# A state-space scan by single heads instead of pairs, and another order of the work ahead of it

**Trace summary.** How to read it: one execution, slowest core, us unless ns; L and a number is a source line. 1 busy time by engine, 2 the same in 40 slices (tenths; PEclk the granted TensorE clock), 3 DMA queues, 4 the chain that set the end, 5 groups by cost and what they waited for, 6 DMA issues and landing times.

```text
span 2032.8 us, 23317 instructions
## 1 busy us (share of the span) xinstructions
PE 1943.8 (96%) x9168; PEld 1577.3 (78%) x9168; DVE 1103.3 (54%) x1337; ACT 786.1 (39%) x1014; POOL 179.4 (9%) x128
## 2 busy tenths in 40 slices
PE   6889999999999997999999999899999999999996
PEld 4666788877788886888888888788777888888885
DVE  6775352245435899854555533543566645555434
ACT  5433342245423654452322322543564623223223
POOL 4500000000001454120000000200000200000001
PEclk9899999999999999999999999999899999999998
DMA  9211223211132112112232233232002122322321
GB/s 382 69 57 51 95 83 103 103 54 48 66 103 83 63 63 93 63 63 85 101 103 84 102 105 112 74 101 96 12 1 73 63 88 98 103 86 99 110 97 63
DMA packets 26443, 177.72 MB, mean 87 GB/s; under 512 B 2817, under 2 KB 4993, under 8 KB 5890
## 3 DMA queue, kind: packets, MB, share of 16 engines
q1 hardware_dynamic: 24784, 167.24, 23.9%
q10 hardware_dynamic: 1586, 9.44, 1.2%
HBM read 174.58 MB, written 2.10 MB: 87 GB/s over the span
## 4 chain that ended last, share of the span: by engine, by line
PE 81%; DVE 9%; ACT 5%; issue 3%; DMA 1%; POOL 0%; DVEq 0%; ACTq 0%
PE PS L556 22%; PE PS L558 22%; PE PS L557 22%; DVE PS L2082 3%; PE PS L1048 2%; PE PS L1058 2%; PE PS L624 1%; PE PS L623 1%; PE PS L622 1%; DMA RAW<-w 1%; PE PS L917 1%; PE PS L898 1%; ACT X L1457 1%; DVE XC L1741 1%; DVE WL L1647 1%
## 5 line engine op out<-in xcount | busy, mean ns | idle before, releaser
L556 PE MATMUL PS<-H,WH 128*128 128x512 f32 (+1 forms) x1616 | 626.0, 387 | 37.3 <-DVE XC L1741 12.7
L557 PE MATMUL PS<-L,WH 128*128 128x512 f32 (+1 forms) x1616 | 618.0, 382 | 0.0
L558 PE MATMUL PS<-H,WL 128*128 128x512 f32 (+1 forms) x1616 | 618.0, 382 | 0.0
L1647 DVE TENSOR_TENSOR WL<-RAW,WH 128x2048 fp32r<-128x2048 f32 x136 | 315.1, 2317 | 268.7 <-ACT WH L1088 264.4
L556 PEld LDWEIGHTS PS<-H,WH 128*128 128x128 f32 x1616 | 306.0, 189 | 105.6 <-issue 24.9
L1088 ACT ACTIVATE WH<-RAW 128x2048 fp32r<-128x2048 f32 x144 | 274.6, 1908 | 220.2 <-PE PS L558 182.4
L558 PEld LDWEIGHTS PS<-H,WL 128*128 128x128 f32 x1616 | 305.7, 189 | 59.3
L557 PEld LDWEIGHTS PS<-L,WH 128*128 128x128 f32 x1616 | 306.0, 189 | 57.7 <-issue 0.8
L442 POOL TENSOR_TENSOR L<-X,H 128x512 fp32r<-128x512 f32 x32 | 44.7, 1404 | 1339.8 <-ACT H L1459 761.2
L1528 ACT ACTIVATE TT<-TT 128x512 f32<-128x512 f32 x44 | 27.8, 632 | 310.4 <-DVE TT L2311 310.4
L556 PE MATMUL PS<-FH,WH 128*128 128x512 f32 (+1 forms) x376 | 142.8, 380 | 0.0
(11 more groups left out here) (346 smaller groups left out, 2643.1 us busy)
## 6 DMA issues: line engine op xcount, KB each, us to landing
RAW<-w SPq DMA_DIRECT2D x148, 1024.0 KB, 4.9
ADA<-w_ada ACTq DMA_DIRECT2D x4, 1024.0 KB, 24.1
ADA<-w_ada SPq DMA_DIRECT2D x4, 1024.0 KB, 22.6
GA<-w_gate SPq DMA_DIRECT2D x1, 4096.0 KB, 19.5
PWR<-w_ple ACTq DMA_DIRECT2D x2, 1024.0 KB, 4.9
out<-X SPq DMA_DIRECT2D x8, 256.0 KB, 2.1
X<-x_t SPq DMA_DIRECT2D x2, 512.0 KB, 6.3
X<-x_t ACTq DMA_DIRECT2D x2, 512.0 KB, 7.3
```

The lines of the kernel that those rows point to most:

```text
L556: nc.tensor.matmul(ps, wh, xh, start=start, stop=False, skip_group_check=skip)
L557: nc.tensor.matmul(ps, wh, xl, start=False, stop=False, skip_group_check=skip)
L558: return nc.tensor.matmul(ps, wl, xh, start=False, stop=stop, skip_group_check=skip)
L1647: v.tensor_tensor(WL[:, p], RAW[:, p], WH[:, p].bitcast(F32), ALU.subtract).then_inc(w_lo, 1)
```

**Timings so far.**

| what | value |
|---|---|
| time, median of 3 runs (lowest, highest) | 2034.61 us (2033.58, 2035.96) |
| the profiled execution's own time, and its span | 2034.61 us, 2032.8 us |
| TensorE matmul busy | 1943.8 us, 96% of the span |
| VectorE busy | 1103.3 us, 54% |
| ScalarE busy | 786.1 us, 39% |
| GpSimd busy | 179.4 us, 9% |
| mean granted TensorE clock | 0.986 of full speed |
| TensorE's share of the chain that ended last | 81% |

**Reference program.**

```python
xbc = silu(causal_depthwise_conv(xbc, conv_w, conv_b))
xs, bm, cm = split(xbc)                       # 1024, 128, 128 channels
dt = softplus(dt_raw + dt_bias)
a = dt * -exp(a_log)
a_cs = cumsum(a within each chunk of 128)
lmat = exp(where(tril, a_cs[l] - a_cs[s], -inf))      # per head and chunk
cb = einsum("bclgn,bcsgn->bgcls", cc, bc)             # per group and chunk
y_diag = einsum("bgrcls,bcsgrp->bclgrp", cb * lmat, xs * dt)
decay_states = exp(a_cs[last] - a_cs)
states = einsum("bclgn,bgrcl,bclgrp->bcgrpn", bc, decay_states, xs * dt)
...
y = y_diag + (c, earlier states, exp(a_cs)) + d_skip * xs
...
# the rest: forgetting attention, gates, output projection; then a second block
# (convolution module, gated feed-forward, stick-breaking attention, feed-forward)
```

**Modification.** The work around the q slots is put in another order, and the scan goes by single heads:

- The running sums (a matmul over the decay steps) move from the middle of xbc slot 4 to the middle of slot 3, and the transposes of CST from behind the first q step to ahead of slot 4. Slot 4 is followed by q steps 0 to 4 without anything between.
- On VectorE split_lo of slot 4 moves from the middle of the step-size chain to behind it, the convolution of slot 2 behind the running sums, split_lo of slot 5 behind that convolution. On ScalarE the gate sums are cut into two halves and moved around.
- cb is made group by group, the first group one step earlier; ScalarE waits for each group by itself.
- MT holds two heads instead of four. TensorE's order for a head is seg of the next head, one q step, y of this head. In y the seven products of one head go one after the other, where before the products of two heads, which write the upper and the lower 64 partitions of a bank, took turns. VectorE's subtraction of head h waits for y of head h - 2.

```diff
--- before.py
+++ after.py
@@ -193,7 +193,7 @@
         SELE = at("SELE", 192, [P, HPG, P], F32R)
         BTOK = at("BTOK", A + 74, [P, NT, P])
         CBM = at("CBM", A + 76, [P, 2, T])
-        MT = at("MT", A + 80, [P, 4, T])
+        MT = at("MT", A + 80, [P, 2, T])
         SU = at("SU", A + 84, [P, T])
         UT, ET, W1, T0, T1, LN1, DT = (at(n, A + 86 + 0.625 * k, [P, NT, SMALL])
                                        for k, n in enumerate(("UT", "ET", "W1", "T0", "T1", "LN1", "DT")))
@@ -744,13 +744,12 @@
                                  skip_group_check=True).then_inc(cs_ps, 1)
 
             slot(Step(2), "xbc", (hl, hl), midway=step_rows)
-            slot(Step(3), "xbc", (hl, hl))
-            slot(Step(4), "xbc", (hl, hl), midway=running_sums)
-            slot_step(0, "q", (hl, hl))
+            slot(Step(3), "xbc", (hl, hl), midway=running_sums)
             pe.wait_ge(cst_ready, 1)
             for c in range(NT):
                 mm = nc.tensor.transpose(PS[0:64, 7, c * P:(c + 1) * P], CST[:, c, :], IDENT[:])
             mm.then_inc(csp_ps, 1)
+            slot(Step(4), "xbc", (hl, hl))
 
 
             def xt(i):
@@ -769,13 +768,13 @@
                     mm = nc.tensor.transpose(PS[:, 4, c * P:(c + 1) * P], XC[:, KC, c * P:(c + 1) * P], IDENT[:])
                 mm.then_inc(bt_ps, 1)
 
-            def cb():
-                pe.wait_ge(bt_ready, 1)
+            def cb(g):
+                if g == 0:
+                    pe.wait_ge(bt_ready, 1)
+                r = slice(g * SSM_N, (g + 1) * SSM_N)
                 for c in range(NT):
                     cc = slice(c * P, (c + 1) * P)
-                    for g in range(SSM_GROUPS):
-                        r = slice(g * SSM_N, (g + 1) * SSM_N)
-                        mm = nc.tensor.matmul(PS[:, 4 + g, cc], XC[r, KC, cc], XC[r, KC + 1, cc], start=True, stop=True)
+                    mm = nc.tensor.matmul(PS[:, 4 + g, cc], XC[r, KC, cc], XC[r, KC + 1, cc], start=True, stop=True)
                 mm.then_inc(cb_ps, 1)
 
             def decay(r):
@@ -796,7 +795,7 @@
                                           XDD[:, c, g * T:(g + 1) * T], start=True, stop=True)
                 mm.then_inc(st_ps, 1)
 
-            for k in range(1, 5):
+            for k in range(5):
                 slot_step(k, "q", (hl, hl))
             pe.wait_ge(xc_ready, COUNT["xbc"] - 1)
             pe.wait_ge(tok_ready, 1)
@@ -811,9 +810,10 @@
             slot_step(7, "q", (hl, hl))
             xt(4)
             slot_step(8, "q", (hl, hl))
+            cb(0)
             xt(5)
             slot_step(9, "q", (hl, hl))
-            cb()
+            cb(1)
             xt(6)
             slot_step(10, "q", (hl, hl))
             xt(7)
@@ -846,36 +846,33 @@
                 nc.tensor.matmul(ps, IDB[:], M_SSM[:].unsqueeze(1).to_broadcast([P, NT, P]), start=False,
                                  stop=True).then_inc(seg_ps, 1)
 
-            def y(i):
-                g, r = divmod(2 * i, HPG)
-                pe.wait_ge(mt_ready, 2 * i + 2)
-                if i >= 2:
+            def y(h):
+                i, u = divmod(h, 2)
+                g, r = divmod(h, HPG)
+                pe.wait_ge(mt_ready, h + 1)
+                if u == 0 and i >= 2:
                     pe.wait_ge(y_used, i - 1)
-                if i == 0:
+                if h == 0:
                     pe.wait_ge(st_ready, NT - 1)
                     pe.wait_ge(ce_ready, HPG)
                 for c in range(NT):
                     cc = slice(c * P, (c + 1) * P)
-                    for u in range(2):
-                        h = 2 * i + u
-                        mm = nc.tensor.matmul(PS[u * 64:u * 64 + 64, 4 + i % 2, cc], XD[:, c, h * 64:h * 64 + 64],
-                                              MT[:, h % 4, cc], start=c == 0, stop=True, skip_group_check=True)
-                    for u in range(2 if c else 0):
-                        mm = nc.tensor.matmul(PS[u * 64:u * 64 + 64, 4 + i % 2, cc],
-                                              ST[g * 64:g * 64 + 64, c - 1, (r + u) * 64:(r + u) * 64 + 64],
-                                              CE[g * 64:g * 64 + 64, r + u, cc], start=False, stop=True,
+                    ps = PS[u * 64:u * 64 + 64, 4 + i % 2, cc]
+                    mm = nc.tensor.matmul(ps, XD[:, c, h * 64:h * 64 + 64], MT[:, h % 2, cc], start=c == 0,
+                                          stop=True, skip_group_check=True)
+                    if c:
+                        mm = nc.tensor.matmul(ps, ST[g * 64:g * 64 + 64, c - 1, r * 64:r * 64 + 64],
+                                              CE[g * 64:g * 64 + 64, r, cc], start=False, stop=True,
                                               skip_group_check=True)
                 mm.then_inc(y_ps, 1)
 
 
             seg(0)
-            seg(1)
-            for i in range(KC):
-                for u in range(2):
-                    slot_step(2 * KC + 2 * i + u, "q", (hl, hl))
-                    if i + 1 < KC:
-                        seg(2 * i + 2 + u)
-                y(i)
+            for h in range(SSM_HEADS):
+                if h + 1 < SSM_HEADS:
+                    seg(h + 1)
+                slot_step(2 * KC + h, "q", (hl, hl))
+                y(h)
             gemm("z", (hl, hl))
 
             for j in range(COUNT["k"]):
@@ -1178,23 +1175,24 @@
             act.wait_ge(dt_w, 1)
             a(LN1[:], W1[:], ACT.Ln).then_inc(dt_l, 1)
             split_hi(Step(0), 1, 4)
-            gate_sums(range(0, KC))
-            split_hi(Step(0), 1, 5)
+            gate_sums(range(0, 4))
             act.wait_ge(dt_x, 1)
             a(DDT[:], DDT[:], ACT.Exp).then_inc(dt_d, 1)
             tables("silu_and_others")
-            xbc(2)
+            split_hi(Step(0), 1, 5)
             act.wait_ge(csp_ps, 1)
             a(CSX[0:64], PS[0:64, 7, :], ACT.Copy).then_inc(csx_hi, 1)
+            xbc(2)
+            gate_sums(range(4, KC))
+            xbc(3)
             split_hi(Step(0), 1, 6)
-            xbc(3)
             xbc(4)
             tables("exp_and_others")
             act.wait_ge(bt_ps, 1)
             a(BTOK[:].rearrange("p c n -> p (c n)"), PS[:, 4, :], ACT.Copy).then_inc(bt_ready, 1)
             split_hi(Step(0), 1, 7)
-            act.wait_ge(cb_ps, 1)
             for g in range(SSM_GROUPS):
+                act.wait_ge(cb_ps, g + 1)
                 a(CBM[:, g, :], PS[:, 4 + g, :], ACT.Copy).then_inc(cb_ready, 1)
             for r in range(HPG):
                 act.wait_ge(e_ps, r + 1)
@@ -1219,7 +1217,7 @@
                 if h == KC + 2:
                     q_copy(Step(2), (GROUP0["q"] + 2) % 2)
                 act.wait_ge(seg_ready, h + 1)
-                a(MT[:, h % 4, :], MT[:, h % 4, :], ACT.Exp).then_inc(seg_exp, 1)
+                a(MT[:, h % 2, :], MT[:, h % 2, :], ACT.Exp).then_inc(seg_exp, 1)
 
             def z(s, p):
                 evacuated(s, "z")
@@ -1227,7 +1225,7 @@
                 a(rows(ZS, s.val(2), 2), PS[:, 2 * p:2 * p + 2, :], ACT.Silu).then_inc(bank_free, 1)
             tables("silu_and_others")
             q_copy(Step(3), (GROUP0["q"] + 3) % 2)
-            act.wait_ge(y_ps, KC)
+            act.wait_ge(y_ps, SSM_HEADS)
             slots("z", z)
 
             def gates(stage, bias0, name):
@@ -1765,7 +1763,6 @@
             dve.wait_ge(dt_w, 1)
             own.did(v.tensor_scalar(T0[:], W1[:], -1.0, HALF_ULP, ALU.add, ALU.max))
             own.did(v.tensor_scalar(T1[:], W1[:], 1.0, None, ALU.is_equal))
-            split_lo(Step(0), 1, 4)
             own.settle()
             own.did(v.reciprocal(T0[:], T0[:]))
             own.did(v.tensor_tensor(T1[:], T1[:], ET[:], ALU.mult))
@@ -1784,7 +1781,7 @@
             own.did(v.scalar_tensor_tensor(DA[:, :, S], DT[:, :, S], -1.0,
                                            AEXP[:].unsqueeze(1).to_broadcast([P, NT, SSM_HEADS]), ALU.mult, ALU.mult))
             v.tensor_copy(DA[:, :, SSM_HEADS:24], DT[:, :, 32:SMALL]).then_inc(da_ready, 1)
-            xbc(Step(2))
+            split_lo(Step(0), 1, 4)
 
             dve.wait_ge(cs_ps, 1)
             sums = PS[:, 6, 0:24 * NT].rearrange("p (c h) -> p c h", c=NT)
@@ -1793,12 +1790,13 @@
             v.tensor_copy(CST[:, :, 32:SMALL], sums[:, :, SSM_HEADS:24]).then_inc(cst_ready, 1)
             own.settle()
             v.tensor_tensor(DDT[:], total, CST[:, :, S], ALU.subtract).then_inc(dt_x, 1)
-            split_lo(Step(0), 1, 5)
             dve.wait_ge(dt_d, 1)
             v.tensor_tensor(DDT[:], DDT[:], DT[:, :, S], ALU.mult).then_inc(tok_ready, 1)
-            xbc(Step(3))
+            xbc(Step(2))
             dve.wait_ge(csx_hi, 1)
             v.tensor_tensor(CSX[64:P], PS[0:64, 7, :], CSX[0:64].bitcast(F32), ALU.subtract).then_inc(csx_lo, 1)
+            split_lo(Step(0), 1, 5)
+            xbc(Step(3))
             dve.wait_ge(gate_mul, KC)
             xbc(Step(4))
             split_lo(Step(0), 1, 6)
@@ -1839,30 +1837,30 @@
             def seg(h):
 
```

(38 more changed lines are left out.)

**Estimate beforehand.** TensorE was taken as full in the scan, with waits ahead of it. -10 us ahead of the scan and +7.5 us in it (5 us for heads, 2.3 us for weight splits) gave -2.5 us: 2032 us, range 2026 to 2039.

**Effect.** Run time went up by 0.52%.

| | before | after |
|---|---|---|
| time, median | 2034.61 us | 2044.87 us (2044.2 to 2046.12) |
| ratio, 95% interval | | 1.0052 (1.0041 to 1.0064) |
| span of the profiled execution | 2032.8 us | 2042.6 us |
| scan: first seg matmul to the first projection matmul behind the last y | 144.46 to 195.78 us, 51.3 us | 133.02 to 205.63 us, 72.6 us |

The kernel became slower by 0.52%, about 10.3 us. The two traces place it: the scan began 11.4 us earlier and took 21.3 us longer, and 21.3 - 11.4 = 9.9 us is the growth of the span (9.8 us).

A forecast was written before the change was run, and what follows sets the result against it.

The forecast's parts named there:

- The gain ahead of the scan: Before the scan: running sums in slot 3 stall about 6 us, later waits vanish; -10 us, after 0.5 us for split cb.
- The size of y: In the scan: y of one head alone, no longer taking turns between partition halves, booked at 1.35 us against 1.21.
- The hand-over through two MT tiles: In the scan: y waits for seg, subtraction and multiplication behind the last y, 2.1 us, 0.15 more than the step covers.
- The weight splits inside the loop: In the scan loop: two weight splits, no longer hidden by four MT tiles, add 2.3 us.
- The way to the other side: In the scan: lone y 1.5 us or more, each hand-over 0.3 us longer; scan loses 15 us, kernel near 2040 us.

**Why the prediction was wrong.**

The forecast was 2032 us, with a range from 2026 to 2039 us, made of 10 us won ahead of the scan and 7.5 us lost in it; a slower kernel had been given a chance of 0.20. The kernel took 2044.87 us against 2034.61 us. The main cause of the slowdown is that the scan takes the heads one at a time, so that the products y of two heads, which write different partition halves, no longer run beside each other: with nothing changed in the kernel before but the order of y's products, head after head instead of in turns, it took 2053.1 us, a ratio of 1.0088 (1.0072 to 1.0105), and its scan 18.7 us more. With the change's scan left out and its front kept, it took 2023.37 us, a ratio of 0.9935.

- **The gain ahead of the scan was right, and a little small.** Forecast: a stall of about 6 us for the running sums inside slot 3, slot 4 at the same moment as before, no later waits, 10 us won. Measured: a stall of 5.8 us, slot 4 at 87.56 against 88.0 us, and the scan 11.4 us earlier, though cb had grown by 1.1 us (one call with 16 records in 1.09 us became two with 8 records in 1.08 us each), twice what was booked. The run with the new front alone confirms it at about 12 us.
- **The size of y was the step that failed, the term that was mis-sized.** Forecast: 1.35 us for a head alone, against 1.21 us as its half of a pair, because I took the pair's 2.43 us for 14 products as mostly serial work and booked 12% for the lost turns. Measured: 2.38 us, nearly the time of the pair, in the changed kernel and in the kernel before with only the order altered. That is 1.17 us for each of 16 heads, 18.7 us, where 16 x 0.14 = 2.2 us were booked. The half of a pair's time is the cost of a head only if the two do not share the engine; here they shared it completely, and the pair's 2.43 us was the time of one. With both heads still in turns but written to the same half, y of a pair took 3.92 us. With the four XD products of a head ahead of its three ST products in the changed kernel, y of a head took 1.81 us and the kernel 2037.48 us: part of the 2.38 us is the going back and forth between the two kinds, which a pair did once for two heads.
- **The hand-over through two MT tiles was sized rightly, and is small.** Forecast: y starts 2.1 us behind the last y, by a seg, a subtraction and a multiplication, 0.15 us more than a step and a seg take. Measured: 2.11 us, on that path (last y ended at 147.71 us, subtraction at 148.48 us, multiplication at 149.09 us, y at 149.82 us). With four tiles and the multiplication ahead of the next subtraction it was 2.01 to 2.05 us, and the scan took 71.4 instead of 72.6 us: the hand-over is worth about 1 us in all. The length of y does not change it, because the seg that it waits for stands behind the last y; with y at 1.81 us it was 2.11 us as well.
- **The weight splits inside the loop were booked too high for a y of this length.** Forecast: 2.3 us. The head with the first split took 4.60 us (y at 136.23 and 140.83 us) against 4.49 us and the one with the second 4.51 us, so about 0.1 us. The longer y hid them: with y at 1.81 us these two heads took 4.60 and 4.06 us against 3.93 us, 0.8 us in all.
- **Beside y** a head took 4.49 - 2.38 = 2.11 us, against 1.95 us before, and the scan 2.6 us more. About half of it is the hand-over. The rest stays without it: seg together with the change to the projection step took 0.38 us behind a y (147.71 to 148.09 us), against 0.28 us behind a projection step (153.91 to 154.19 us, kernel before). Which property of the order costs that 0.1 us was not tried.
- **The way to the other side** had the right place and half the size: it let y reach 1.5 us and added 0.3 us of hand-over a head, for 2040 us. The first was far exceeded, the second did not come; the path was the right one, and its size again that of the forecast.

A hint stood in the timeline of TensorE of the kernel before (start us, us, operation, records of 128 columns in y and in the transposes), though a weak one:

```profile
122.69 0.60 PE L762 MATMUL PS<-IDENT,XC 128*128 128x128 f32 x4
123.13 0.60 PE L769 MATMUL PS<-IDENT,XC 128*128 128x128 f32 x4
123.48 0.48 PE L556 MATMUL PS<-H,WH 128*128 128x512 f32 x1
...
149.99 0.66 PE L861 MATMUL PS<-MT,XD 128*64 128x128 f32 x8 [0.64 <-DVE MT L1859]
150.58 0.44 PE L864 MATMUL PS<-CE,ST 64*64 64x128 f32 x4
```

Four transposes, one record each, took 0.44 us (122.69 to 123.13 us) and the next four 0.35 us, so 0.09 to 0.11 us a record, one behind the other on the whole array. In y the first eight records took 0.59 us (149.99 to 150.58 us), 0.074 us a record. A rate better than that of single full-width instructions suggests that two run at once. At 0.09 to 0.11 us a record the 14 records of a lone head come to 1.2 to 1.5 us (an estimate), about the 1.35 us that were booked; the 2.38 us could not be read from these rows. The order-only variant measured them.

The Trainium skill, TensorE: Matmul & The Clock Gate, "Why this matters for your kernels", says that matmuls with few output rows run concurrently when each output is put on another slice of PSUM partitions. The runs agree: with the two heads on two halves a step of two products took 0.37 us, on one half 0.58 us. The Trainium skill, TensorEngine Tiling (Array Packing), "Overview", puts the gain for a dimension of 64 or less at up to two times; here it was 2 x 2.38 / 2.43 = 1.96 times against head after head, and 3.92 / 2.43 = 1.61 times against turns on one half.

**What to carry to other kernels.**

Before a loop over pairs is turned into one over single items, look whether the two items of a pair write different partition halves (or read different row halves) and take turns on TensorE: then the pair's time is that of one, and the single item costs all of it. Price such an item by a run that changes nothing but the order, never by half of the pair. Fewer tiles and tighter hand-overs are what catches the eye in such a diff, and here they were worth 1 us of 21.

**What the runs showed of the hardware.**

- Float32 products of 128 columns with 64-column weights: a second one on the other partition half added 0.01 us (0.37 us for two, 0.36 us for one), a second one on the same half 0.22 us (0.58 us for two).
- Going from a product with 128 rows of weights to one with 64 rows, or back, cost about 0.14 us beside the 0.22 us of the product. Four of one kind followed by three of the other took 1.81 us (1.02 + 0.79), the same seven alternating 2.38 us. Whether the rows or the fresh operands behind them cause it was not separated.
- The same was seen with row halves: cb's products of the two groups, which read the lower and the upper 64 partitions and write two banks, took 1.09 us in turns (128.71 to 129.80 us, kernel before) and 1.08 us for each group alone (114.20 to 115.28 us and 117.28 to 118.36 us, kernel after).
